# Six projection units moved from between the gram matrices and the inverse levels into one run of ten

## The chip, the cores and the metric

The kernel runs on one core of a Trainium2 chip. The metric is the device time of one execution in microseconds (us). Three executions of the kernel before took 1475.32, 1475.83 and 1477.95 us; their median is 1475.83 us.

The engines are named as in the profile: PE is the matrix engine (PEld its weight loads), DVE, ACT and POOL are the vector, scalar and general engines, SP issues most of the loads. Each runs its own list of instructions in order, and semaphores tie the lists together.

## The reference, cut to what matters

One step of a decoder layer is computed for a prompt of 512 tokens and 8 single samples. The input is normed and projected, and two groups of heads read the result:

```python
z = xn @ w_in                       # columns: r, k, v, lora, gate | q, k, v, gate
y_r, S_T = rwkv7_branch(...)        # 16 heads x 64, a recurrence over tokens
o_att = dilated attention(...)      # 16 heads x 64, three patterns
y = x + concat(y_r, o_att) @ w_out
```

The recurrence of the first group is

```python
S = S * w_t + (S @ a_t) b_t^T + v_t k_t^T
y_t = S @ r_t
```

The kernel does not walk it token by token. It takes chunks of 128 tokens. In a chunk, products of the scaled vectors give four triangular 128x128 matrices for each head (the *grams*), one of them is a unit triangular matrix N whose inverse is needed, and the rest is matrix products with that inverse.

## The kernel before

**Pairs and units.** Heads are worked on in pairs, eight pairs of the recurrent group (`pair_a`, i = 0 to 7) and then eight of the attention group. While pair i computes its heads, PE also computes the projection columns that the next pair needs: four tiles of 128 columns, each summed over 16 slices of the model width. One slice of one tile is a *unit* (`multiply_unit`, L470): the operands are split into a rounded half and its rest, so a unit is three products, each in two matmuls of 260 columns, six matmuls on L483 in all. A pair has 4 x 16 = 64 units, numbered u = 0 to 63.

**Where units stand.** A unit depends on nothing that the pair computes, so units fill the time in which PE would wait for DVE or ACT. The table `BEHIND_A` (L166) says how many units stand behind each step of a pair, `spread` (L193) deals out the numbers in the order of the steps, and `fill(name)` (L826) emits them. What is not named in the table goes behind the last step.

**What hangs on the numbers.** ACT and POOL follow the same table (`act_feed`, `pool_feed`): at every unit with u % 8 = 1 ACT rounds the next half tile of weights (L456) and POOL forms its rest (L466), and at u = 15, 31, 47 and 63 ACT copies a finished tile out of the accumulator (`evacuate`, L491). Their place in ACT's list is the step at which that unit stands.

**The grams of a pair.** For each chunk c, `grams(c)` (L867) issues four matmuls, a pair of instructions each, into two of the four banks `head_banks`, one bank for each head. DVE multiplies each bank by the causal mask into SBUF (`masked`, L1674), and so frees the bank. Chunk 2 goes into the banks of chunk 0, so it waits for DVE's step `g01`, the mask of chunk 0's second head. Then four transposes on L880 (`nn01`) wait for `g11`, and `grams(3)` waits for `g20`. After it come transposes by token (`tokb`, `tokk`, `tokv`, L886) and a second set on L880 (`nn23`).

**The inverse.** N is inverted by doubling, five levels for 64x64 blocks (L909 to L937) and a sixth that joins the two halves of 128. Eight blocks of each pair form halves a and b. In a level PE multiplies N by X transposed (L919), DVE masks the product (L1711), PE multiplies it from both sides (L929, L934), and DVE subtracts the two results from X and its transpose (L1717). Each product of PE waits for the DVE step ahead of it, and the next level's first product of half a waits only for half a, so the two halves work past each other. After level 5 come L943 and L954 (the join), with single units behind them, and then the chunks' recurrence (L959 onward).

**ACT's list at this place.** Behind the copies of `tokb`, `tokk`, `tokv` and `nn23` (L1289) ACT issues the DMA on L1293, which loads the samples' vectors (`RV`) that DVE first reads on L1744, in the recurrence.

Of the kernel before, what the change touches and what calls it, by code (L numbers as in the profile page):

```python
# [143 lines left out]
class Arena:  # L144
# [3 lines left out]
    def take(self, *shape):  # L148
# [6 lines left out]
        elif len(shape) == 3:  # L155
# [7 lines left out]
LV = range(1, LEVELS)  # L163
GRAMS = ("g00", "g01", "g10", "g11", "g20", "g21", "nn01", "g30", "g31")
UNITS = 4 * KT
BEHIND_A = {"lora": 4, "kk": 3, "tail": 5, "bonus": 4, "vec": 4, "g11": 1, "g21": 1, "tokb": 2, "nn23": 4, "dx2b": 2, "dx4b": 2,  # L166
            "qt6b": 1, "dx6b": 1,
            **{f"{s}{c}": 1 for c in range(NC) for s in ("rhs", "u", "s")},
            **{f"y{c}": 2 for c in range(NC)}, "st": 2, "mean": 3}
# [23 lines left out]
def spread(behind, names, units=UNITS):  # L193

    behind = dict(behind)
    behind[names[-1]] = behind.get(names[-1], 0) + units - sum(behind.values())
    assert behind[names[-1]] >= 0, behind[names[-1]]
    out, at = {}, 0
    for k in names:
        out[k] = range(at, at + behind.get(k, 0))  # L200
        at += behind.get(k, 0)
    return out


def build(nc, x_prompt, x_sample, state_wkv, state_shift, cache_k, cache_v, norm_w, w_in, mu_shift,
# [19 lines left out]
    with ExitStack() as ctx:  # L225
# [192 lines left out]

        span_a, span_b = spread(BEHIND_A, PE_A.names), spread(BEHIND_B, PE_B.names)
        span_short = spread(BEHIND_SHORT, PE_B.names, OWN)  # L420
# [1529 lines left out]
```

## Time and profile before

| | us |
|---|---|
| three runs | 1475.32, 1475.83, 1477.95 |
| profiled execution, its own time | 1477.88 |
| span of that execution, first to last instruction | 1476.1 |
| PE busy in the span | 1436.9 |
| DVE, ACT, POOL busy | 696.9, 514.1, 580.2 |
| PE: first instruction of the grams of the third pair | at 304.65 |
| the same of the fourth pair | at 393.18 |

The span lies inside the profiled execution's own time, 1.8 us shorter. A busy time of PE is no measure of how dense its work is: ends of matmuls are modelled, and short matmuls with gaps of some tens of ns count as busy throughout. Where PE waits is read from the idle time ahead of an instruction, and what the wait costs from the distance of two starts. The profile also lists the share of the matrix engine's full clock that was granted (PEclk): 1.00 is 2.4 GHz and 0.50 is 1.2 GHz. The mean over the span is 0.993.

All eight pairs run alike: the starts of their grams lie 88.5 to 89.0 us apart. Rows are shown for the third pair, at 304 to 344 us, and for the end of the inverse of the eighth, at 776 to 788 us.

### The profile page before, as it was taken

How to read it: one execution, taken by the hardware profiler on the slowest of the kernel's cores; microseconds unless marked ns; L12 is line 12 of the kernel's file. 1: busy time of each engine (PE TensorE's matmuls, PEld its weight loads, DVE VectorE, ACT ScalarE, POOL GpSimd, SP SyncE). 2: the span in 40 equal slices, each digit the busy share in tenths (PEclk: the TensorE clock that was granted, in tenths of full speed). 3: DMA queues.
4: the chain of work that ended last, by engine and by line, in shares of the span. 5: the costliest groups of instructions: out<-in, count | busy, mean ns of one | idle time of the engine just before them, and what ended most of it. 6: DMA issues, size and time to landing. Idle time of an engine off the chain costs nothing.

```text
span 1476.1 us, 34271 instructions
## 1 busy us (share of the span) xinstructions
PE 1436.9 (97%) x14670; PEld 1349.6 (91%) x14670; DVE 696.9 (47%) x1447; ACT 514.1 (35%) x856; POOL 580.2 (39%) x740
## 2 busy tenths in 40 slices
PE   5999999999999999999999999999999999899998
PEld 5998999999999899999999989989899898699998
DVE  7117475664847557475663435353353444600000
ACT  6233242422514233242422544434444343322221
POOL 6353241422424134141422434444344443954442
PEclk8999999999999999999999999999999999999999
DMA  6233131321313113131311853736537374445361
GB/s 201 81 88 91 32 96 37 80 54 45 88 38 87 40 45 103 28 100 36 81 51 37 200 122 106 165 88 146 124 104 164 90 169 123 138 130 155 105 164 46
DMA packets 252084, 143.08 MB, mean 97 GB/s; under 512 B 12109, under 2 KB 245006, under 8 KB 251406
## 3 DMA queue, kind: packets, MB, share of 16 engines
q1 hardware_dynamic: 228316, 125.90, 33.6%
q10 hardware_dynamic: 23618, 15.00, 3.5%
q8 instruction: 116, 1.90, 0.6%
q14 instruction: 34, 0.28, 0.1%
HBM read 125.36 MB, written 15.45 MB: 95 GB/s over the span
## 4 chain that ended last, share of the span: by engine, by line
PE 87%; POOL 3%; DVE 3%; issue 1%; ACT 1%; ACTq 0%; DVEq 0%; POOLq 0%
PE acc L483 59%; PE head_banks L929 3%; PE head_banks L934 3%; PE head_banks L919 2%; PE head_banks L871 2%; PE head_banks L1073 1%; PE head_banks L1093 1%; POOL XL L764 1%; PE head_banks L1086 1%; PE head_banks L1042 1%; PE head_banks L971 1%; PE head_banks L980 1%; PE head_banks L838 1%; PE head_banks L997 1%; PE head_banks L886 1%
## 5 line engine op out<-in xcount | busy, mean ns | idle before, releaser
L466 POOL TENSOR_TENSOR WL<-WR,WH 128x256 fp32r<-128x256 f32 (+1 forms) x656 | 508.0, 806 | 862.5 <-ACT WH L456 842.3
L483 PE MATMUL acc<-XH,WH 128*128 128x260 f32 (+1 forms) x2624 | 574.6, 300 | 8.6 <-POOL WL L466 5.3
L483 PE MATMUL acc<-XH,WL 128*128 128x260 f32 (+1 forms) x2624 | 529.2, 283 | 0.0
L483 PE MATMUL acc<-XL,WH 128*128 128x260 f32 (+1 forms) x2624 | 528.5, 283 | 0.0
L483 PEld LDWEIGHTS acc<-XH,WH 128*128 128x128 f32 (+1 forms) x2624 | 405.1, 189 | 43.3 <-issue 31.4
L483 PEld LDWEIGHTS acc<-XL,WH 128*128 128x128 f32 (+1 forms) x2624 | 405.0, 188 | 0.0
L483 PEld LDWEIGHTS acc<-XH,WL 128*128 128x128 f32 (+1 forms) x2624 | 404.4, 188 | 0.0
L456 ACT ACTIVATE WH<-WR 128x1024 fp32r<-128x1024 f32 (+1 forms) x164 | 171.4, 1047 | 122.2 <-PE acc L483 114.6
L491 ACT ACTIVATE AREN<-acc 128x520 f32<-128x520 f32 (+1 forms) x82 | 49.5, 603 | 371.6 <-PE acc L483 364.3
L1923 DVE TENSOR_TENSOR AREN<-head_banks,AREN 128x512 f32<-128x512 f32 x16 | 11.1, 692 | 169.2 <-PE head_banks L1144 169.2
L1717 DVE TENSOR_TENSOR AREN<-AREN,head_banks 128x128 f32<-128x128 f32 x160 | 46.2, 289 | 33.8 <-PE head_banks L929 19.2
L1454 ACT ACTIVATE AREN<-head_banks 128x128 f32<-128x128 f32 (+3 forms) x64 | 28.1, 439 | 96.3 <-PE head_banks L1086 95.9
L1711 DVE TENSOR_TENSOR AREN<-head_banks,CA 128x256 f32<-128x256 f32 x80 | 34.0, 426 | 50.9 <-PE head_banks L919 49.9
L929 PE MATMUL head_banks<-AREN 64*64 64x32 f32 x1280 | 53.1, 219 | 3.6 <-DVE AREN L1711 3.2
L1674 DVE TENSOR_TENSOR AREN<-head_banks,CA 128x512 f32<-128x512 f32 x64 | 40.5, 685 | 30.8 <-PE head_banks L871 30.8
L934 PE MATMUL head_banks<-AREN 64*64 64x32 f32 x1280 | 53.5, 219 | 0.3 <-issue 0.3
L929 PEld LDWEIGHTS head_banks<-AREN 64*64 64x64 f32 x1280 | 46.4, 134 | 7.2 <-issue 6.3
L1851 DVE CUSTOM_DVE_ANT_0 AREN<-head_banks,AREN 128x128 f32<-128x128 f32 (+3 forms) x64 | 30.7, 487 | 47.0 <-PE head_banks L1073 47.0
L1864 DVE CUSTOM_DVE_ANT_0 AREN<-AREN 128x128 f32<-128x128 f32 (+3 forms) x64 | 40.5, 633 | 19.8 <-ACT AREN L1443 19.4
L919 PE MATMUL head_banks<-AREN 64*64 64x64 f32 x1280 | 49.2, 221 | 0.0
L919 PEld LDWEIGHTS head_banks<-AREN 64*64 64x64 f32 x1280 | 42.7, 134 | 4.7
L934 PEld LDWEIGHTS head_banks<-AREN 64*64 64x64 f32 x1280 | 46.6, 135 | 0.4 <-issue 0.4
(238 smaller groups left out, 1606.3 us busy)
## 6 DMA issues: line engine op xcount, KB each, us to landing
WR<-in_w_in SPq DMA_DIRECT2D x128, 512.0 KB, 4.1
WR<-in_w_out SPq DMA_DIRECT2D x32, 512.0 KB, 6.9
out<-AREN ACTq DMA_DIRECT2D x32, 256.0 KB, 3.3
AREN<-in_cache_k_win SPq DMA_DIRECT2D x16, 384.0 KB, 8.2
AREN<-in_cache_v_win SPq DMA_DIRECT2D x16, 384.0 KB, 8.8
mix_scratch<-AREN ACTq DMA_DIRECT2D x16, 260.0 KB, 4.1
AREN<-in_x_prompt SPq DMA_DIRECT2D x4, 1024.0 KB, 7.7
AREN<-in_cache_k_win SPq DMA_DIRECT2D x8, 512.0 KB, 7.0
```

The lines of the kernel that those rows point to most:

```text
L456: act.activation(WH[:, place, :, 0:M], WR[:, k % 4, :, 0:M], ACT.Copy).then_inc(s_hi, 1)
L466: rest = pool.tensor_tensor(WL[:, place, j:j + 2, 0:M], WR[:, k % 4, j:j + 2, 0:M], WH[:, place, j:j + 2, 0:M].bitcast(F32), ALU.subtract)
L483: mm = pe.matmul(acc[0:M, hf, 0:HT], w[:, (4 * g + k) % 3, j, 0:M], x[:, kt, hf * HT:(hf + 1) * HT], start=(kt == 0 and n == 0), stop=(kt ...
L491: act.activation(dst, ACC[t % 2][0:M, :, 0:HT], ACT.Copy).then_inc(s_evac, 1)
L919: mm = pe.matmul(HB[k, bank, (q % 4) * 64:(q % 4 + 1) * 64], NN[k, q, k], XT[k, q, :], start=True, stop=True)
L929: mm = pe.matmul(HB[k, bank_y, (q % 4) * 32:(q % 4 + 1) * 32], X[k, q, :], half_of(QT[k, q, :], l, 1), start=True, stop=True)
L934: mm = pe.matmul(HB[k, bank_x, (q % 4) * 32:(q % 4 + 1) * 32], QT[k, q, :], half_of(X[k, q, :], l, 0), start=True, stop=True)
L1674: dve.tensor_tensor(GR[:, c, 4 * h:4 * h + 4, :].rearrange("p (s k) t -> p s k t", s=2), HB[:, bank, :].rearrange("p (s k t) -> p s k t", ...
L1711: dve.tensor_tensor(QT[:, four(h), :], HB[:, bank, 0:256].rearrange("p (q t) -> p q t", q=4), bc(ca[f"lev{l}t"], 4), ALU.mult).then_inc(a_ ...
L1717: dve.tensor_tensor(part, part, HB[:, bank, 0:128].rearrange("p (q n m) -> p q n m", q=4, m=2 ** l), ALU.subtract).then_inc(a_dve, DVE_A.o ...
L1851: dve.tensor_tensor_reduce(out=SC2[:, j % 2, 0:n], in0=HB[:, j % 2, 0:n], in1=BTB[:, h, T - n:T], scale=-1.0, scalar=3e38, op0=ALU.add, op ...
L1864: dve.tensor_tensor_reduce(out=PP[:, j % 2, 0:n], in0=EE[:, j % 2, 0:n], in1=cb["mult"][:, T - n:T], scale=1.0, scalar=0.0, op0=ALU.mult, ...
```

## The change

Two entries of the table that stood among the grams (`g11`, `g21`, one unit each) and two that stood behind levels 2 and 4 (`dx2b`, `dx4b`, two units each) are taken out, and the entry `nn23`, behind the last transposes ahead of level 1, goes from four units to ten. The table's sum is the same, so everything from unit 32 on stays where it was.

```diff
-BEHIND_A = {"lora": 4, "kk": 3, "tail": 5, "bonus": 4, "vec": 4, "g11": 1, "g21": 1, "tokb": 2, "nn23": 4, "dx2b": 2, "dx4b": 2,
+BEHIND_A = {"lora": 4, "kk": 3, "tail": 5, "bonus": 4, "vec": 4, "tokb": 2, "nn23": 10,
             "qt6b": 1, "dx6b": 1,
```

On PE, in the grams of every pair of the recurrent group: `acc` is the projection's accumulator, written on L483 by units, and `head_banks` holds the grams.

```order
 L483 MATMUL acc<-XH,WL 128x260 x2
-L871 MATMUL head_banks<-AREN 128x256 x8
-L483 MATMUL acc<-XH,WH 128x260 x2
-L483 MATMUL acc<-XL,WH 128x260 x2
-L483 MATMUL acc<-XH,WL 128x260 x2
-L871 MATMUL head_banks<-AREN 128x256 x4
-L483 MATMUL acc<-XH,WH 128x260 x2
-L483 MATMUL acc<-XL,WH 128x260 x2
-L483 MATMUL acc<-XH,WL 128x260 x2
+L871 MATMUL head_banks<-AREN 128x256 x12
 L880 MATMUL head_banks<-CA,AREN 128x128 x4
 L871 MATMUL head_banks<-AREN 128x256 x4
```

The matmuls of chunks 0, 1 and 2 now follow one another, and the transposes of `nn01` stand right behind them.

On PE, between level 2 and level 3 of the inverse (the same between 4 and 5):

```order
 L929 MATMUL head_banks<-AREN 64x32 x8
 L934 MATMUL head_banks<-AREN 64x32 x8
-L483 MATMUL acc<-XH,WH 128x260 x2
-L483 MATMUL acc<-XL,WH 128x260 x2
-L483 MATMUL acc<-XH,WL 128x260 x2
-L483 MATMUL acc<-XH,WH 128x260 x2
-L483 MATMUL acc<-XL,WH 128x260 x2
-L483 MATMUL acc<-XH,WL 128x260 x2
 L919 MATMUL head_banks<-AREN 64x64 x16
```

The first product of a level now follows the last of the level ahead of it at all four borders between the five levels, as it did at two of them.

On ACT, behind the copies of `tokb` to `nn23`: L491 empties the accumulator of units 16 to 31, and L1293 is the load of `RV`.

```order
 L1289 ACTIVATE AREN<-head_banks 128x512 x4
 L456 ACTIVATE WH<-WR 128x1024
+L491 ACTIVATE AREN<-acc 128x520
 L1293 DMA AREN<-vec_scratch 128x1x384
-L491 ACTIVATE AREN<-acc 128x520
 L1303 ACTIVATE AREN<-AREN 64x4x64 x2
```

Unit 31 is now the last of the run of ten, so its copy, and the wait for that unit, stand ahead of the load.

## Rows read from the trace of the kernel before

**Rows 1.** The profile's page, busy time (share of the span) and instructions of PE.
```profile
PE 1436.9 (97%) x14670; PEld 1349.6 (91%) x14670; DVE 696.9 (47%) x1447; ACT 514.1 (35%) x856; POOL 580.2 (39%) x740
```
**Rows 2.** Waits of PE: line, what it waited for, total us, times, longest.
```profile
PE head_banks L929 <- DVE AREN L1711: 3.2, 21, 0.2
```
**Rows 3.** Timeline of PE, third pair, grams: start, us, line, operation, count.
```profile
304.65 2.00 PE L871 MATMUL head_banks<-AREN 64*128 64x256 f32 x16
306.58 0.51 PE L483 MATMUL acc<-XH,WH 128*128 128x260 f32 x2
...
307.50 1.13 PE L871 MATMUL head_banks<-AREN 64*128 64x256 f32 x8
308.56 0.51 PE L483 MATMUL acc<-XH,WH 128*128 128x260 f32 x2
...
309.39 0.60 PE L880 MATMUL head_banks<-CA,AREN 128*128 128x128 f32 x4
309.92 1.14 PE L871 MATMUL head_banks<-AREN 64*128 64x256 f32 x8
310.99 0.66 PE L886 MATMUL head_banks<-CA,AREN 128*128 128x128 f32 x4
...
314.94 0.40 PE L483 MATMUL acc<-XH,WH 128*128 128x260 f32 x2
...
316.37 0.40 PE L483 MATMUL acc<-XH,WH 128*128 128x260 f32 x2
```
**Rows 4.** Timeline of DVE, third pair: masks of grams, mask of a level.
```profile
305.81 1.29 DVE L1674 TENSOR_TENSOR AREN<-head_banks,CA 128x512 f32<-128x512 f32 x2 [3.51 <-PE head_banks L871]
...
305.81 2.49 DVE L1674 TENSOR_TENSOR AREN<-head_banks,CA 128x512 f32<-128x512 f32 x4 [3.51 <-PE head_banks L871]
308.66 1.29 DVE L1674 TENSOR_TENSOR AREN<-head_banks,CA 128x512 f32<-128x512 f32 x2 [0.36 <-PE head_banks L871]
...
317.91 0.42 DVE L1711 TENSOR_TENSOR AREN<-head_banks,CA 128x256 f32<-128x256 f32 x1 [1.42 <-PE head_banks L919]
```
**Rows 5.** Timeline of PE, third pair, levels 1 to 5 of the inverse.
```profile
317.18 1.15 PE L919 MATMUL head_banks<-AREN 64*64 64x64 f32 x32
318.48 0.66 PE L929 MATMUL head_banks<-AREN 64*64 64x32 f32 x16
...
320.34 1.35 PE L919 MATMUL head_banks<-AREN 64*64 64x64 f32 x32
...
323.62 0.51 PE L483 MATMUL acc<-XH,WH 128*128 128x260 f32 x2
...
325.26 1.15 PE L919 MATMUL head_banks<-AREN 64*64 64x64 f32 x32
...
328.42 1.35 PE L919 MATMUL head_banks<-AREN 64*64 64x64 f32 x32
...
333.33 1.15 PE L919 MATMUL head_banks<-AREN 64*64 64x64 f32 x32
```
**Rows 6.** Busy time by stretch, PE, PEld, DVE, ACT, POOL (count), then PEclk, DMA.
```profile
776.20:780.70 4.50, 4.17 (x114) 3.84 (x113) 2.42 (x7) 1.44 (x3) 0.00 (x0) 1.00 0.01 4
780.80:787.50 6.70, 6.70 (x38) 6.35 (x39) 0.83 (x2) 2.50 (x5) 2.79 (x4) 0.50 0.05 7
```
**Rows 7.** Timeline of PE, first and fourth unit behind level 5, third and eighth pair.
```profile
337.74 0.51 PE L483 MATMUL acc<-XH,WH 128*128 128x260 f32 x2
...
342.06 0.49 PE L483 MATMUL acc<-XH,WH 128*128 128x260 f32 x2
...
780.64 0.71 PE L483 MATMUL acc<-XH,WH 128*128 128x260 f32 x2
...
788.00 0.49 PE L483 MATMUL acc<-XH,WH 128*128 128x260 f32 x2
```
**Rows 8.** Timeline of DVE, third pair, first reader of the samples' vectors.
```profile
343.78 0.22 DVE L1744 TENSOR_TENSOR AREN<-AREN,CA 128x64 f32<-128x64 f32 x1
```

## The prediction

> **What bounds the kernel now.** I read the busy times first: PE is at work for 1436.9 us, 97% of the span, in 14670 matmuls [rows 1], so the time is the length of PE's list plus the gaps in it. Second the waits of PE: the only one that belongs to the levels of the inverse is L929 for DVE's mask, 3.2 us over 21 waits [rows 2], 0.15 us each, and no wait stands there for the grams. That is no proof that DVE is far from the path: units stand where a wait would. So the third view, the timeline of PE through one pair, decides. I take the third pair and measure from start to start. The other seven show the same distances, but for an extra 0.2 to 0.5 us in a level or two, so a sum for one pair is taken times eight.
>
> **The change part by part.** Six units per pair change their place; none is added or lost.
>
> *What six units cost in the run of ten.* Inside a run, two units start 316.37 - 314.94 = 1.43 us apart [rows 3], 0.715 us for one. Six more in an existing run add 4.29 us and no new handover. Their cost is certain, as nothing else is in their way: the weights of units 24 to 31 were ready long before.
>
> *What leaving levels 2 and 4 frees.* From level 2's first product to level 3's, with two units between, 325.26 - 320.34 = 4.92 us; for levels 4 and 5, 333.33 - 328.42 = 4.91 us [rows 5]. A border without units shows in the same rows: level 1 to 2 takes 320.34 - 317.18 = 3.16 us, level 3 to 4 takes 328.42 - 325.26 = 3.16 us. In such a border half a's results are long there and half b's arrive as its product is due: the L919 group takes 1.35 us in place of 1.15, and the wait ahead of L929 is gone for it, so the 0.2 us only changes place. Level 2, which already starts without units, needs 323.62 - 320.34 = 3.28 us up to its unit, which is 3.16 and a handover of 0.12, so a delay does not build up from level to level. I take 3.16 for the new borders: 4.92 + 4.91 - 2 x 3.16 = 3.51 us freed. Four units cost 4 x 0.715 = 2.86 us in the run, so this part gains 0.65 us per pair. The gain is handovers: each pair of units between levels took 1.76 us where the run takes 1.43.
>
> *What leaving the grams frees.* From the first gram to `tokb` the rows show 310.99 - 304.65 = 6.34 us with two units [rows 3]. Without them PE is through chunks 0 and 1 at 306.58 and then needs banks that DVE is still reading. DVE's first two masks end at 305.81 + 1.29 = 307.10, all four at 305.81 + 2.49 = 308.30 [rows 4]. From the end of a DVE step to PE's next product I take 0.15 us: the level mask ends at 317.91 + 0.42 = 318.33 and L929 starts at 318.48 [rows 4, 5]. Then chunk 2 starts at 307.25 (before: 307.50). Its first head is ready for DVE 308.66 - 307.50 = 1.16 us later, 308.41, and that mask ends 0.69 us on, 309.10 (the two masks of 1.29 us start 0.6 us apart). The transposes `nn01` need the fourth mask, 308.30, and start at 308.45. Chunk 3 needs the bank freed at 309.10, so it starts at 309.25; `tokb` follows after 310.99 - 309.92 = 1.07 us, at 310.32. Before it was 310.99. So 0.67 us come free where two units of 1.43 us were: a loss of 0.76 us per pair. Two thirds of what these units filled comes back as waits of PE for L1674. Bounds: with no delay from DVE to PE the same chain ends at 310.06, with 0.30 us at 310.62, so the loss lies between 0.50 and 1.06 us.
>
> *The copies.* ACT's copy of `nn01` follows the transposes and ends before `tokb` is due, as it starts 0.9 us earlier with them. The copy of the second tile moves ahead of the load of RV, and with it a wait for the whole run of ten. Level 1 then starts at about 317.18 + 4.29 - 0.67 = 320.8, so ACT copies by 321.6 and issues the load; DVE reads it first at 343.78 [rows 8], still 22 us later. Behind the load in ACT's list stand only the copies after level 5. The tile itself is free earlier, which nobody waits for.
>
> *Sum.* -0.65 + 0.76 = +0.11 us per pair, +0.9 us for eight. The profiled execution took 1477.88 us (span 1476.1 and 1.8 around it), so it becomes 1478.8. The runs' median is 2.05 us below that execution, and the profile says why it may be: in the eighth pair the granted clock is 0.50 from 780.8 to 787.5 [rows 6], and the stretch from the first to the fourth unit behind level 5 takes 788.00 - 780.64 = 7.36 us there against 342.06 - 337.74 = 4.32 us in the third pair [rows 7], 3.04 us more. A run without that event is about 3 us shorter, which is about the spread of the three runs. On the median the forecast is 1475.83 + 0.9 = 1476.7 us.
>
> **The rivals.** *Slower: the clock falls more often.* The event above stands right behind level 5. From 776.2 to 780.7 PE was busy for 4.17 of 4.50 us at the full clock [rows 6], with small products only, and then 1.2 GHz was granted for 6.7 us. Small products alone can bring the clock down, then, and the change takes units out from among them: 17 us from level 1 to the join without a unit, where it was 6.4 us at most. Against it: the levels between units, 6.4 us each, ran at the full clock in all pairs, and the new stretch repeats them; level 5 and the join, where it fell, stood without units before. If it falls once in each pair, it is eight events of 3.04 us, 24 us, and 1476.7 + 24 = 1501 us; from two events more than before it leaves the range of no change, at 1482.8. A fall inside the levels would cost more. The Trainium skill (TensorE: Matmul & The Clock Gate, "HAM oscillation — how this bites in real kernels") lays the fall of the clock to idle gaps of PE between bursts of matmuls; by that rule nothing would change, as no level has such a gap. The trace does not agree: the fall at 780.8 came with PE busy for 93% of the stretch before.
>
> *Faster: DVE does not hold the grams.* If the banks were free in time, the grams would take 1.93 (chunks 0 and 1) + 1.06 + 0.53 + 1.07 = 4.59 us [rows 3] and free 1.75 us: a gain of 0.32 and 0.65 us per pair, 7.8 us, 1468 us. Only the timeline of DVE speaks, and against it: the first four masks fill 305.81 to 308.30 without a gap.
>
> *Slower: the levels need the cover.* If at each of the two new borders PE waited as long as the handovers there take now, 4.92 - 3.16 - 1.43 = 0.33 us, the 0.66 us per pair turn the sum to +0.77, 6.2 us in all, 1482 us. The two bare borders in the rows speak against it.
>
> *The load of RV late*: it would take 22 us of delay.
>
> **How the numbers follow.** Forecast (exchange of handovers for gram waits) 0.68, clock falls more often 0.16, levels need cover 0.06, grams free of DVE 0.08, anything else 0.02. The forecast's own range, with the bounds of the gram waits (-2.1 to +2.4 us) and an event more or less, is 1473.5 to 1480. The 8-in-10 range keeps it, one to three more falls of the clock, and the case of the levels: 1472 to 1486. A measurement of this kernel can tell 0.2%, 2.95 us, from no change. Of the forecast 0.58 lies within that, and 0.02 of the rivals; slower takes 0.07 of the forecast, nearly all of the two slower rivals, together 0.27; faster 0.13.
>
> **What would show it.** A new wait of PE at L871 for L1674, about 0.6 and 0.2 us in each pair, some 6 us in all; chunk 0 to `tokb` 5.67 us; all four borders of the levels 3.16 us; level 1 about 3.6 us later behind the first gram; from the first gram to the unit behind level 5 the same as before within 0.3 us. I am wrong if PEclk shows 0.50 in several pairs, if no wait for L1674 appears, or if a border is longer than 3.3 us.

## The result and the profile after

| | before | after |
|---|---|---|
| median of six runs, us | 1475.57 | 1496.53 |
| lowest, highest | 1475.06, 1478.91 | 1484.85, 1501.71 |
| profiled execution, its span | 1477.88, 1476.1 | 1501.71, 1499.9 |

The ratio is 1.0134, 95% interval 1.0116 to 1.0153: slower by 20 us. The runs after lie 17 us apart, those before 4 us. All six runs after have a lower mean granted clock, 0.979 to 0.990, than the profiled execution before, 0.993. Ratios, here and below, leave out runs over 1.5% above the fastest of their kernel (two in the third experiment, one of 1748.71 us of the kernel before beside the last one); medians are of all runs.

The waits of PE after (line, what it waited for, total us, times, longest) answer to [rows 2]:

```profile
PE head_banks L871 <- DVE AREN L1674: 4.1, 8, 0.5
...
PE head_banks L919 <- issue: 2.9, 3, 1.1
PE head_banks L943 <- issue: 1.9, 2, 1.1
```

The first was forecast, as 0.6 and 0.2 us in each pair, some 6 us in all; of it the list shows 0.5 us per pair, 4.1 in all. The other two were not: "issue" is idle time for which the trace knows no releaser.

The timeline of PE after, in the third pair, answers to [rows 3] and [rows 5]:

```profile
309.77 2.00 PE L871 MATMUL head_banks<-AREN 64*128 64x256 f32 x16
312.28 1.14 PE L871 MATMUL head_banks<-AREN 64*128 64x256 f32 x8 [0.51 <-DVE AREN L1674]
313.48 0.66 PE L880 MATMUL head_banks<-CA,AREN 128*128 128x128 f32 x4
314.19 1.13 PE L871 MATMUL head_banks<-AREN 64*128 64x256 f32 x8
315.26 0.66 PE L886 MATMUL head_banks<-CA,AREN 128*128 128x128 f32 x4
...
325.81 1.15 PE L919 MATMUL head_banks<-AREN 64*64 64x64 f32 x32
...
328.96 1.35 PE L919 MATMUL head_banks<-AREN 64*64 64x64 f32 x32
...
332.12 1.35 PE L919 MATMUL head_banks<-AREN 64*64 64x64 f32 x32
...
335.28 1.35 PE L919 MATMUL head_banks<-AREN 64*64 64x64 f32 x32
...
338.44 1.35 PE L919 MATMUL head_banks<-AREN 64*64 64x64 f32 x32
...
342.84 0.51 PE L483 MATMUL acc<-XH,WH 128*128 128x260 f32 x2
```

Chunk 0 to `tokb` takes 315.26 - 309.77 = 5.49 us, all four borders of the levels 3.16, and the first gram to the unit behind level 5 takes 33.07 us, against 337.74 - 304.65 = 33.09 before [rows 3, 7]. The second wait of the grams shows in the starts alone: from the transposes on L880 to chunk 3 it takes 314.19 - 313.48 = 0.71 us, against 309.92 - 309.39 = 0.53 before [rows 3]. In this pair the change costs nothing. The starts of the eight pairs, by the same timeline, show that it is not so in all:

```profile
126.94 0.49 PE L871 MATMUL head_banks<-AREN 64*128 64x256 f32 x2
221.06 0.49 PE L871 MATMUL head_banks<-AREN 64*128 64x256 f32 x2
309.77 0.49 PE L871 MATMUL head_banks<-AREN 64*128 64x256 f32 x2
398.29 0.49 PE L871 MATMUL head_banks<-AREN 64*128 64x256 f32 x2
487.21 0.49 PE L871 MATMUL head_banks<-AREN 64*128 64x256 f32 x2
581.67 0.49 PE L871 MATMUL head_banks<-AREN 64*128 64x256 f32 x2
678.49 0.49 PE L871 MATMUL head_banks<-AREN 64*128 64x256 f32 x2
773.44 0.49 PE L871 MATMUL head_banks<-AREN 64*128 64x256 f32 x2
```

The third takes 88.52 us, as before; the first, fifth, sixth and seventh take 94.12, 94.46, 96.82 and 94.95, together 26 us more than four such pairs. The busy times by stretch (PE, PEld, DVE, ACT, POOL with counts, then PEclk, DMA share, GB/s) show what these four have in common, as [rows 6] showed it once before; the last line is the bare levels of the third pair:

```profile
159.40:169.50 10.10, 10.10 (x84) 9.51 (x82) 2.09 (x6) 3.27 (x7) 2.78 (x4) 0.50 0.05 10
521.20:531.30 10.10, 9.72 (x51) 9.26 (x52) 0.83 (x2) 2.82 (x6) 2.78 (x4) 0.50 0.20 54
610.00:626.90 16.90, 16.90 (x212) 16.31 (x210) 4.47 (x14) 3.38 (x7) 2.79 (x4) 0.50 0.02 4
712.40:722.50 10.10, 10.09 (x60) 9.63 (x60) 1.25 (x3) 2.75 (x6) 2.78 (x4) 0.50 0.17 41
...
325.80:343.00 17.20, 16.86 (x498) 16.00 (x498) 10.45 (x31) 1.49 (x4) 0.00 (x0) 1.00 0.15 41
```

Four stretches of 10 to 17 us at 1.2 GHz in place of one of 6.7. Yet 17 us of levels without a unit ran at the full clock in the third pair, and in the second, fourth and eighth. What is new just ahead of a fall is in the timeline of PE, here in the sixth pair:

```profile
607.17 0.54 PE L919 MATMUL head_banks<-AREN 64*64 64x64 f32 x11
608.78 0.81 PE L919 MATMUL head_banks<-AREN 64*64 64x64 f32 x21 [1.07 <-issue]
609.73 0.96 PE L929 MATMUL head_banks<-AREN 64*64 64x32 f32 x16
610.44 1.11 PE L934 MATMUL head_banks<-AREN 64*64 64x32 f32 x16
```

In the middle of a group PE stops for 1.07 us with nothing to wait for, and at 609.9 the clock goes to one half: the L934 group takes 1.11 us where it takes 0.66.

### The profile page after: what moved, and what is told of

Same layout as the page of the kernel before. It is cut to its first block, busy times and chain, and to the rows that moved or that the text cites. A ratio compares the mean times of both kernels' runs of the same rounds, so it can differ in the third digit from the quotient of the medians.

```text
span 1499.9 us, 34271 instructions
## 1 busy us (share of the span) xinstructions
PE 1452.7 (97%) x14670; PEld 1366.2 (91%) x14670; DVE 696.1 (46%) x1447; ACT 514.9 (34%) x856; POOL 579.2 (39%) x740
## 4 chain that ended last, share of the span: by engine, by line
PE 86%; DVE 3%; POOL 3%; issue 1%; ACT 1%; ACTq 0%; DVEq 0%; POOLq 0%
PE acc L483 58%; PE head_banks L929 3%; PE head_banks L919 3%; PE head_banks L934 3%; PE head_banks L871 2%; PE head_banks L1073 1%; PE head_banks L1093 1%; POOL XL L764 1%; PE head_banks L1086 1%; DVE AREN L1674 1%; PE head_banks L1042 1%; PE head_banks L971 1%; PE head_banks L980 1%; PE head_banks L838 1%; PE head_banks L997 1%
## 5 line engine op out<-in xcount | busy, mean ns | idle before, releaser
L483 PE MATMUL acc<-XH,WH 128*128 128x260 f32 (+1 forms) x2624 | 574.6, 300 | 8.6 <-POOL WL L466 5.3
L483 PE MATMUL acc<-XH,WL 128*128 128x260 f32 (+1 forms) x2624 | 531.7, 284 | 0.0
L483 PE MATMUL acc<-XL,WH 128*128 128x260 f32 (+1 forms) x2624 | 530.9, 284 | 0.0
L483 PEld LDWEIGHTS acc<-XH,WH 128*128 128x128 f32 (+1 forms) x2624 | 407.9, 190 | 37.6 <-issue 26.0
L483 PEld LDWEIGHTS acc<-XL,WH 128*128 128x128 f32 (+1 forms) x2624 | 407.5, 190 | 0.0
L483 PEld LDWEIGHTS acc<-XH,WL 128*128 128x128 f32 (+1 forms) x2624 | 406.9, 189 | 0.0
L491 ACT ACTIVATE AREN<-acc 128x520 f32<-128x520 f32 (+1 forms) x82 | 49.5, 603 | 268.6 <-PE acc L483 261.3
L929 PE MATMUL head_banks<-AREN 64*64 64x32 f32 x1280 | 55.2, 223 | 2.0 <-DVE AREN L1711 1.1
L934 PE MATMUL head_banks<-AREN 64*64 64x32 f32 x1280 | 55.9, 223 | 0.6 <-issue 0.6
L919 PE MATMUL head_banks<-AREN 64*64 64x64 f32 x1280 | 53.6, 224 | 2.9 <-issue 2.9
L1303 ACT ACTIVATE AREN<-AREN 64x256 f32<-64x256 f32 x32 | 13.3, 416 | 122.0 <-DVE AREN L1717 121.6
L929 PEld LDWEIGHTS head_banks<-AREN 64*64 64x64 f32 x1280 | 48.4, 139 | 4.7 <-issue 3.2
L919 PEld LDWEIGHTS head_banks<-AREN 64*64 64x64 f32 x1280 | 46.0, 136 | 6.9 <-issue 3.2
L934 PEld LDWEIGHTS head_banks<-AREN 64*64 64x64 f32 x1280 | 49.0, 140 | 0.8 <-issue 0.8
```

The source lines that it names most:

```text
L483: mm = pe.matmul(acc[0:M, hf, 0:HT], w[:, (4 * g + k) % 3, j, 0:M], x[:, kt, hf * HT:(hf + 1) * HT], start=(kt == 0 and n == 0), stop=(kt ...
L491: act.activation(dst, ACC[t % 2][0:M, :, 0:HT], ACT.Copy).then_inc(s_evac, 1)
L919: mm = pe.matmul(HB[k, bank, (q % 4) * 64:(q % 4 + 1) * 64], NN[k, q, k], XT[k, q, :], start=True, stop=True)
L929: mm = pe.matmul(HB[k, bank_y, (q % 4) * 32:(q % 4 + 1) * 32], X[k, q, :], half_of(QT[k, q, :], l, 1), start=True, stop=True)
L934: mm = pe.matmul(HB[k, bank_x, (q % 4) * 32:(q % 4 + 1) * 32], QT[k, q, :], half_of(X[k, q, :], l, 0), start=True, stop=True)
```

## The experiments

All are edits of the kernel before; each ratio is to times of the kernel before from the same chip (medians 1475.29 to 1475.60 us, and 1478.11 for the last experiment), while experiments that are compared with one another can come from different chips. What is said of falls and gaps is read from one profiled execution of each kernel. Theory 1: the levels in a row bring the clock down. The rival: the waits among the grams, or PE's gaps by themselves, are the cost. Theory 2, formed after the first four runs, says where the gaps are from.

**Only the grams bare.**

```diff
-"g11": 1, "g21": 1, "tokb": 2, "nn23": 4, "dx2b": 2, "dx4b": 2,
+"tokb": 2, "nn23": 6, "dx2b": 2, "dx4b": 2,
```

> Only the two units among the grams go to the run ahead of the inverse (six there); the units behind levels 2 and 4 stay. Theory 1 (the levels without units bring the clock down, the grams cost only their waits): chunk 0 to tokb 5.48 us as in the changed kernel, 0.86 us freed for 1.43 us of units, so 0.57 us per pair, 4.6 us in all, about 1480 us, and no more stretches of 0.50 than the kernel before has (none or one). Rival (the waits among the grams are what costs): most of the 21 us is here, 1490 us or more.

1487.21 us, ratio 1.0078 (1.0055 to 1.0100): 7 us over theory 1's number and 3 under the rival's, so both missed. Pairs without a disturbance take 89.2 to 89.4 us, 0.7 to 0.9 more than before, a little over the 0.57 expected. But the clock fell twice: at 249.9 us, at the join and with no gap ahead of it, as in [rows 6], and at 328.4 us, in a level 2 behind which its units still stand, right behind such a gap:

```profile
326.38 0.51 PE L934 MATMUL head_banks<-AREN 64*64 64x32 f32 x11
328.00 0.31 PE L934 MATMUL head_banks<-AREN 64*64 64x32 f32 x5 [1.11 <-issue]
328.14 0.86 PE L929 MATMUL head_banks<-AREN 64*64 64x32 f32 x16
```

So it is not only the long stretch: levels that this edit does not touch got a gap that they did not have.

**Only the levels bare.**

```diff
-"tokb": 2, "nn23": 4, "dx2b": 2, "dx4b": 2,
+"tokb": 2, "nn23": 8,
```

> Only the four units behind levels 2 and 4 go to the run ahead of the inverse (eight there); the units among the grams stay. Theory 1: three or four stretches of 10 to 17 us at a PEclk of 0.50 in the inverse of eight pairs, 5 to 8 us each, against 5.3 us saved at handovers, so 1485 to 1495 us with a spread of 10 us or more from run to run. Rival (the grams cost): no fall of the clock beyond one, and 1475.6 - 5.3 = 1470 us.

1491.01 us, 1.0103 (1.0061 to 1.0144), 1483.68 to 1497.83: within theory 1's span, and the rival's 1470 is out. The profiled execution, at 1487.24, has two falls where three or four were expected, of 6.8 and 17.1 us, and eight gaps of 0.5 to 1.3 us (distance of two starts).

**One unit back, ahead of the join.**

```diff
-"g11": 1, "g21": 1, "tokb": 2, "nn23": 4, "dx2b": 2, "dx4b": 2,
+"tokb": 2, "nn23": 9, "dx5b": 1,
```

> The changed kernel with one unit of its run of ten put back, behind level 5 and ahead of the join L943. Theory 1a (the clock falls at level 5 and the join, the sparsest place, as it did in the kernel before): the falls are gone, 1475.6 for the changed kernel without falls and 0.33 us per pair for the handover, about 1478 us. Theory 1b (the five levels in a row bring it down by themselves, with gaps of about 1 us in which PE waits for nothing but its own list): falls stay, those that begin within levels 3 to 5, 1483 to 1497 us, and each has such a gap of 0.6 to 1.3 us ahead of it.

1490.75 us, 1.0091 (1.0057 to 1.0124), ten runs from 1478.38 to 1505.90. In the profiled execution no fall stands at the join; one of 20.5 us begins within level 4 of the last pair, behind the longest gap of all. That is 1b, and 1a alone is out. The two quickest runs, 1478.38 and 1479.78 at granted clocks of 0.996 and 0.995, are near the 1478 us expected of this kernel without falls.

```profile
775.68 0.30 PE L919 MATMUL head_banks<-AREN 64*64 64x64 f32 x3
777.56 1.16 PE L919 MATMUL head_banks<-AREN 64*64 64x64 f32 x29 [1.57 <-issue]
```

The busy times of the stretch behind it:

```profile
778.40:798.70 20.30, 20.27 (x231) 19.30 (x228) 5.04 (x15) 3.86 (x8) 2.78 (x4) 0.50 0.04 10
```

**The four units together behind level 3.**

```diff
-"nn23": 4, "dx2b": 2, "dx4b": 2,
+"nn23": 4, "dx3b": 4,
```

> The kernel before with the four units of levels 2 and 4 put together behind level 3, so the stretches without units are 9.5 us (levels 1 to 3) and 10.7 us (levels 4, 5 and the join) in place of 6.4, 6.4 and 4.4. One handover of 0.33 us less per pair, 2.6 us. Theory 1 (the length of the stretch decides): some falls, one to three per run, 1476 to 1486 us. Rival (only a stretch as long as 17 us brings it down): no more falls than before, 1473 us.

1475.86 us, 1.0003 (0.9991 to 1.0015). The profiled execution, without a fall in the inverse, took 1472.88 us, its pairs 88.20 us against 88.53: the handover of 0.33 us is saved. Five of the ten runs lie from 1472.88 to 1474.32, near the rival's 1473, the other five from 1477.40 to 1479.06, low in the span of theory 1. The median fits neither, and no run of the slower five was traced, so this decides nothing about the length of a stretch.

**The array does more in the same levels.** Here the two products of a level take all 64 columns, of which half is used; the list has no instruction more.

```diff
-HB[k, bank_y, (q % 4) * 32:(q % 4 + 1) * 32], X[k, q, :], half_of(QT[k, q, :], l, 1)
+HB[k, bank_y, (q % 4) * 64:(q % 4 + 1) * 64], X[k, q, :], QT[k, q, :]
-HB[k, bank_x, (q % 4) * 32:(q % 4 + 1) * 32], QT[k, q, :], half_of(X[k, q, :], l, 0)
+HB[k, bank_x, (q % 4) * 64:(q % 4 + 1) * 64], QT[k, q, :], X[k, q, :]
-part, part, HB[:, bank, 0:128].rearrange("p (q n m) -> p q n m", q=4, m=2 ** l)
+part, part, half_of(HB[:, bank, 0:256].rearrange("p (q t) -> p q t", q=4), l, which)
```

With the table of the changed kernel:

> The changed kernel with L929 and L934 multiplying all 64 columns of their moving operand in place of the 32 that are used (DVE picks its half); instructions as many as before, the array does more in the same time, since these matmuls start 0.058 us apart by pairs with 32 columns and L919's with 64 start 0.057 apart. Theory 1 (the clock falls because the levels in a row are sparse, or because a gap makes them sparser): no stretch of 0.50 in the inverse, the gaps of PE of 0.6 to 1.3 us in some pairs stay, and the time is that of the changed kernel without falls and with some 4 us of gaps, 1475 to 1481 us, with a spread under 4 us. Rival (the time goes to the gaps, the clock is incidental; or the clock follows what the matmuls are, not how much the array does): 1490 us or more, falls as before.

1479.25 us, 1.0024 (1.0006 to 1.0042), 1476.42 to 1482.77. The gaps are still there, five from 0.49 to 0.84 us, and the clock stays up in all eight pairs. The first pair, by the timeline of PE:

```profile
154.70 0.55 PE L919 MATMUL head_banks<-AREN 64*64 64x64 f32 x12
155.87 0.81 PE L919 MATMUL head_banks<-AREN 64*64 64x64 f32 x20 [0.62 <-issue]
```

and by the busy times of its bare levels:

```profile
142.00:160.00 18.00, 16.89 (x498) 15.92 (x497) 10.45 (x31) 1.44 (x3) 0.00 (x0) 1.00 0.14 41
```

Of the 21 us between the medians of before and after, 1496.53 - 1479.25 = 17.3 are gone, with the falls and with the longest gaps, and the rest, under 4, is about the sum of the gaps that stayed. This run alone does not part the two: its longest gap, 0.84 us from start to start, is shorter than any behind which the clock fell inside narrow levels (1.25 us and more). The run with only the levels bare, below, parts them. The spread, 6.4 us, is more than the 4 expected: the two slowest runs, 1482.05 and 1482.77, have a granted clock of 0.991 against 0.994 and 0.995 in the others, so a fall may stand in them; they were not traced.

With the table of the kernel before:

> The kernel before with the same 64 columns at L929 and L934. Theory 1: the single fall of 3 us that some of its runs have is gone if it comes from the levels, so 1475 us with little spread; the join stays as sparse as it is. Rival: the wider products cost time, at 0.01 us for each of 640 pairs of matmuls some 6 us, 1481 us.

1475.20 us, 0.9997 (0.9987 to 1.0006), no run over 1476.67. The wide products cost next to nothing: L934 takes 218 ns in place of 219, and a pair 88.6 to 88.7 us in place of 88.5.

With the four units behind level 3:

> The four units of levels 2 and 4 behind level 3, with the 64 columns at L929 and L934. Theory 1: without falls this is the kernel before less one handover per pair, 2.6 us: 1473 us in nearly all runs. Rival: as with 32 columns, 1473 to 1479 us.

1473.24 us, 0.9981 (0.9970 to 0.9992), no run over 1474.64: faster than both kernels. Most of its pairs take 88.27 to 88.30 us, against 88.60 to 88.68 for wide products with the units of before, so the handover of 0.33 us is saved; and none of its ten runs lies as high as the upper five of its narrow twin.

With only the levels bare, and with only the grams bare:

> Units of levels 2 and 4 in the run ahead of the inverse, units among the grams where they were, and the 64 columns at L929 and L934. Theory 1: no fall of the clock in the inverse; against the kernel before with wide products (1475.2 us) the two handovers of 0.33 us per pair are saved, 5.3 us, and gaps of PE at the ends of its loaded blocks come back, 2 to 5 us: 1472 to 1475 us. Rival (what costs in the bare levels is not the clock): near the 1491 us of the narrow one.

> The two units among the grams in the run ahead of the inverse, those behind levels 2 and 4 in place, and the 64 columns at L929 and L934. Theory 1: the 12 us that the narrow one loses are 8 x 0.67 us = 5.4 us of waits among the grams and, for the rest, falls of the clock and gaps; with wide products 1475.2 + 5.4 = 1480.6 us, up to 1482 with gaps. Rival (all of the 12 us are the grams): 1487 us as with narrow products.

The first gave 1477.51 us, 1.0012 (1.0001 to 1.0024), no fall in the inverse and 13 us less than its narrow twin. It missed 1472 to 1475 by the gaps: eight, of 0.56 to 1.31 us, some 6 us, which eat the saved handovers. The narrow twin has eight gaps too, of 0.49 to 1.29 us and 6.8 us in sum, so the 13 us are not the gaps. In the sixth pair the same instruction is late by as much as in the changed kernel (1.07 us above), and here the clock stays up:

```profile
595.57 0.51 PE L919 MATMUL head_banks<-AREN 64*64 64x64 f32 x11
597.17 0.81 PE L919 MATMUL head_banks<-AREN 64*64 64x64 f32 x21 [1.09 <-issue]
...
584.00:606.00 22.00, 20.06 (x521) 18.75 (x521) 10.44 (x31) 2.32 (x6) 1.18 (x2) 1.00 0.13 36
```

The second gave 1482.74 us, 1.0041 (1.0026 to 1.0056), 0.7 us past its bound; pairs without a gap take 89.25 us against 88.65 with wide products and the units among the grams, so the bare grams cost 0.60 us each, 4.8 us. Where the last 2.6 us lie its profiled execution, at 1480.11, does not show.

**Where the gaps are from.** I counted, in the order of PE's starts, at which of its instructions each gap ends. The 32 gaps of over 0.45 us (from start to start) in the levels and the join, in the kernels before and after and the first five experiments, all end at the 193rd or 194th of a block of 256, and 1.2 to 1.5 us after a packet of the queue of instruction loads landed. The profile's page of the changed kernel has 116 such packets, for 29340 matmuls and weight loads, or 29849 instructions with those on semaphores, 257 each:

```profile
q8 instruction: 116, 1.90, 0.5%
```

So a gap is PE at the end of the instructions that it holds, the next block not there yet. The borders without a gap bear this out: of the 411 block borders inside the levels and the join of all kernels here, none is passed sooner than 1.2 us after the packet of its block landed. The 50 with a gap of over 0.3 us are passed 1.2 to 1.6 us after it, those with a gap of under 0.1 us 3.2 us after it in the median. Late packets take hardly longer than the others (1.1 and 1.0 us in the median) but start later, in the median 2.5 us after PE passed the border ahead, the others 0.9 us. Two runs moved the blocks along the list by semaphore increments at its start.

```diff
+for _ in range(96):
+    pe.sem_inc(s_passed, 1)
 pe.wait_ge(s_ident, 16)
```

> The kernel before with 96 semaphore increments at the start of PE's list, where it waits for its first load; nothing else changes, but the blocks of 256 instructions in which PE's list is loaded begin elsewhere in every pair. Theory 2 (gaps come where PE reaches the end of a loaded block in the levels before the next is there, and a gap of over 1 us brings the clock down): the gaps of a few tenths of a us stand in other pairs, and the time moves by 0 to +8 us, with longer gaps and one or two falls in the worst case, and is not faster than 1474 us. Rival (gaps have nothing to do with where blocks begin): 1475.5 us as before, with the one gap of 0.5 us in the second pair.

1483.47 us, 1.0054 (1.0039 to 1.0069). The number lies in the span, but for another reason: the 96 increments run from 1.1 to 15.7 us, longer than the first wait, so the first gram stands at 134.22 us in place of 127.08, and that is nearly the whole loss. The gap of the second pair is gone and no other came. Inconclusive, so a second one with 40, which hide in the first wait, on the kernel with bare levels and wide products:

> The kernel with bare levels and 64 columns, with 40 semaphore increments at the start of PE's list, in the 7 us in which it waits for its first load; the rest is word for word the same. Theory 2 (a gap of PE without a releaser comes where its loaded instructions end, at every 256th, when the next block is late): the gaps move 40 instructions up the program, that is 20 matmuls (each is a weight load and a product): in the first pair from matmuls 269 and 520 behind the first gram to 249 and 500, in the sixth from 423 and 548 to 403 and 528, in the eighth from 535 to 515, where there is a gap at all. Rival (the gaps belong to steps of the program, as half b's turn in L919): they stay at 269, 520, 423, 548, 535. The time stays within 3 us of the unshifted one, 1475 to 1481 us, by how many blocks end inside levels.

1477.54 us, 1.0000 (0.9987 to 1.0013). The gaps moved as theory 2 expects: in the eighth pair from matmul 535 behind the first gram to 515, in the fourth from 437 to 417, in the sixth from 548 to 529. At 269, 520, 423 and 535 nothing is left; at 249, 500 and 403 no gap came. The other five of the eight stand where the unshifted execution has none, and all eight at places 193 to 195 of 256. The same level in the eighth pair, unshifted and shifted (L919 is L921 there):

```profile
776.64 1.20 PE L919 MATMUL head_banks<-AREN 64*64 64x64 f32 x27
778.33 0.38 PE L919 MATMUL head_banks<-AREN 64*64 64x64 f32 x5 [0.49 <-issue]
```

```profile
778.61 0.39 PE L921 MATMUL head_banks<-AREN 64*64 64x64 f32 x7
780.21 0.92 PE L921 MATMUL head_banks<-AREN 64*64 64x64 f32 x25 [1.21 <-issue]
```

20 matmuls earlier. With wide products the two longest gaps inside the levels, 1.43 and 1.49 us from start to start, did not bring the clock down; one of 1.45 us at the join, whose products no edit widened, did, at 337.8 us.

## Why the prediction was wrong

**The sum was right where it applies.** The levels: 3.16 us at all four borders, as taken. The grams: 5.49 us for 5.67. PE followed the second mask 0.05 us after its end, not 0.15, and the chain has two such links: the masks run without a break from 310.94, two take 1.29 us [rows 4], and chunk 2 starts at 312.28.

```profile
310.94 3.80 DVE L1674 TENSOR_TENSOR AREN<-head_banks,CA 128x512 f32<-128x512 f32 x6 [3.51 <-PE head_banks L871]
```

The run of ten, the copies, the late load: as forecast, and the pair without a disturbance is 0.02 us shorter where +0.11 stood.

**The step that failed is the case against the first rival**: "the levels between units, 6.4 us each, ran at the full clock in all pairs, and the new stretch repeats them". The array's work does repeat, and four bare stretches of 17 us did run at the full clock. What PE's list asks of its loads does not. In the third pair's bare levels PE starts 996 instructions in 17.2 us, one block of 256 in 4.4 us; in a run of units 24 in 1.43 us [rows 3], a block in 15 us. A unit between levels is time in which the next block arrives. The profiled execution before had one such gap of half a us, which the prediction saw among its "extra 0.2 to 0.5 us in a level or two" and passed over, and the narrow bare levels had up to eight per execution, the longest 1.79 us. Inside narrow levels the clock fell after each of the five longest, 1.25 us and more, and after none of the shorter ones; at the join it fell after three, of 0.73, 1.01 and 1.35 us, and twice (once in the kernel before, [rows 6]) with none.

**The price was too small.** Not 3.04 us for a fall but 5.6 to 8.3 us in the pairs that had one, with the gap in it: the fall of before came at the end of the inverse, these come earlier, or last 10 to 17 us. The number of falls was inside the range, which allowed one to three more than before: the profiled execution has three more. That its 23.8 us are the rival's 24 is chance, four dear falls in place of eight cheap ones.

**The chance was too small**, 0.16, for a case whose evidence, a fall behind a stretch with PE busy for 93%, stood in the rows. The Trainium skill's rule that was set against it (idle gaps between bursts; TensorE: Matmul & The Clock Gate, "HAM oscillation — how this bites in real kernels") fits part of the falls here: of the ten with narrow products eight came behind a gap, but one that no wait in the kernel makes, two came without one, and with wide products gaps of up to 1.49 us inside the levels brought none. On the loads of instructions the Trainium skill (Runtime: NRT & Kernel Launch, "Instruction fetch mechanics") says that a list is streamed in blocks of 256, the next fetched while one runs, at a cost that is mostly hidden. The trace agrees on the 256; in the bare levels the cost is not hidden, seven gaps with 7.2 us in sum in the changed kernel.

Left open: why the load of one block starts in time and that of the next late. The pattern differs between executions, and what delays a load was not tried. That the gap makes the clock fall, and not both one hidden thing, rests on their order in the rows and on the wide products, which took the falls and left the gaps.

## What to carry to other kernels

Filler between short matmuls can do more than cover waits: here it also kept the array's work dense and gave the instruction loads time. Before taking it out, count instructions per us there, and look for idle time of PE marked "issue", however short. If the clock is what suffers, letting the array multiply columns that nobody needs can be nearly free, as here, where L929 starts a pair of matmuls every 0.058 us with 32 columns and with 64.

## What the runs showed of the hardware

- PE's instruction list can starve it: at 58 instructions per us, gaps of 0.5 to 1.8 us at some borders of its blocks of 256; in the runs of units, with 17 per us, none of that length.
- The granted clock can't be told from PE's busy time alone: with as many instructions and much the same gaps, products over all columns of a level in place of half took the falls out of the profiled execution and 13 us off the median (1491.01 to 1477.51 us, only the levels bare).
- 96 semaphore increments at the head of PE's list start from 1.1 to 15.7 us, 0.15 us apart.
